# Second attention of a two-block model: the value products stand two groups behind the transposes instead of one

### What does this kernel compute?

```python
def block(args):                       # 128 queries at a time
    qb, bi = args
    s = jnp.einsum('bhqd,bhkd->bhqk', qb, kh, preferred_element_type=jnp.float32) * scale
    q_idx = bi * Q_BLOCK + jnp.arange(Q_BLOCK)
    s = jnp.where(key_idx[None, :] <= q_idx[:, None], s, -jnp.inf)
    p = jax.nn.softmax(s, axis=-1)
    return jnp.einsum('bhqk,bhkd->bhqd', p.astype(vh.dtype), vh)
```

### What was edited?

The number of groups between a transpose and its value product becomes a constant, `LAG`, and is set to 2. The SBUF buffer of turned chunks grows from two to three groups. The two PSUM buffers of the transposes stay, and so do all waits but the index of the one for a free SBUF buffer. After the last tile two groups are mixed.

```diff
+    LAG = 2
...
-        pT = s.sb("pT", [P, 2, 4, P])
+        pT = s.sb("pT", [P, LAG + 1, 4, P])
...
                 for c in range(4 * g, min(4 * g + 4, tile_of[n] + 1)):
-                    mm = pe.matmul(psO[:, n % 2, :], pT[:, u % 2, c % 4, :], v[h % 2][:, c, :],
+                    mm = pe.matmul(psO[:, n % 2, :], pT[:, u % (LAG + 1), c % 4, :], v[h % 2][:, c, :],
                                    start=(c == 0), stop=(c == tile_of[n]))
...
                     turn(n, g)
-                    if first_group[n] + g:
-                        mix(*unit_of[first_group[n] + g - 1])
+                    if first_group[n] + g >= LAG:
+                        mix(*unit_of[first_group[n] + g - LAG])
...
-            mix(*unit_of[-1])
+            for u in range(len(unit_of) - LAG, len(unit_of)):
+                mix(*unit_of[u])
...
             wait(turned, u + 1)
-            if u >= 2:
-                wait(mixed, u - 1)
-            copy(pT[:, u % 2, 0:m, :], psP[:, u % 2, 0:m * P].rearrange("p (m t) -> p m t", t=P)).then_inc(kept[kind[n]], 1)
+            if u > LAG:
+                wait(mixed, u - LAG)
+            copy(pT[:, u % (LAG + 1), 0:m, :], psP[:, u % 2, 0:m * P].rearrange("p (m t) -> p m t", t=P)).then_inc(kept[kind[n]], 1)
```

### Where does the old version spend its time?

How to read it: one execution, slowest core, us unless ns; L and a number is a source line. 1 busy time by engine, 2 the same in 40 slices (tenths; PEclk the granted TensorE clock), 3 DMA queues, 4 the chain that set the end, 5 groups by cost and what they waited for, 6 DMA issues and landing times. The chain is left out here.

```text
span 3838.2 us, 67340 instructions
## 1 busy us (share of the span) xinstructions
PE 3653.8 (95%) x23998; PEld 2467.8 (64%) x23999; DVE 2576.1 (67%) x4774; ACT 1593.3 (42%) x3486; POOL 687.5 (18%) x793
## 2 busy tenths in 40 slices
PE   7999999899999988999999899998999999899998
PEld 5677676655584445888888677776666655555554
DVE  1566676565598866887877477876333576677876
ACT  1122221355563432212221376665333222378886
POOL 0010000100172220212120001101000023323332
PEclk9999999999999999999999999999999999999999
DMA  6132222222525578767674312215221044598984
GB/s 254 69 111 75 80 81 89 76 82 84 147 106 199 174 264 320 224 205 235 197 237 117 111 57 72 65 40 157 71 80 70 23 136 148 198 335 289 348 257 106
DMA packets 223877, 574.72 MB, mean 150 GB/s; under 512 B 24682, under 2 KB 97514, under 8 KB 207774
## 3 DMA queue, kind: packets, MB, share of 16 engines
q1 hardware_dynamic: 174398, 395.90, 29.6%
q0 software_dynamic: 49248, 175.79, 15.4%
HBM read 433.57 MB, written 137.93 MB: 149 GB/s over the span
## 5 line engine op out<-in xcount | busy, mean ns | idle before, releaser
L5065 DVE COPY moe_bu<-moe_wu 128x1024 f32 x480 | 299.9, 698 | 38.2 <-DMA moe_wd<-in_w_down 22.2
L4958 PE MATMUL moe_psU<-moe_wu,shared_weights 128*32 x1280 | 283.3, 379 | 7.0 <-DVE moe_bu L5065 4.5
L4958 PE MATMUL moe_psU<-moe_bu,shared_weights 128*32 128x256 f32 x3840 | 284.6, 379 | 2.1 <-issue 2.1
L5025 ACT ACTIVATE moe_bd<-moe_wd 128x1024 f32 x240 | 235.8, 1049 | 51.7 <-PE moe_psD L4978 50.0
L4253 PE MATMUL inp_psU<-shared_weights,inp_w 128*128 128x256 f32 x1024 | 229.8, 379 | 2.5 <-ACT inp_fm L3991 1.8
L4958 PEld LDWEIGHTS moe_psU<-moe_wu,shared_weights 128*32 128x32 f32 x1280 | 139.2, 110 | 134.9 <-issue 34.2
L4253 PEld LDWEIGHTS inp_psU<-shared_weights,inp_w 128*128 128x128 f32 x1024 | 193.5, 190 | 35.1 <-issue 8.0
L1104 PE MATMUL inp_psU<-inp_hT,inp_w 128*128 128x256 f32 x896 | 196.6, 379 | 0.6 <-DVE inp_tm L901 0.6
L1104 PEld LDWEIGHTS inp_psU<-inp_hT,inp_w 128*128 128x128 f32 x896 | 169.2, 190 | 23.5 <-issue 1.0
L1621 DVE TENSOR_SCALAR_CACHE_REDUCE att_junk<-att_psS,att_snk 128x640 f32<-128x640 f32 x128 | 108.1, 882 | 107.3 <-PE att_psS L1538 107.3
L4958 PEld LDWEIGHTS moe_psU<-moe_bu,shared_weights 128*32 128x32 f32 x3840 | 155.9, 110 | 3.9 <-issue 3.8
(11 more groups left out here) (840 smaller groups left out, 8835.9 us busy)
## 6 DMA issues: line engine op xcount, KB each, us to landing
moe_wu<-in_w_up SPq DMA_DIRECT2D x32, 2048.0 KB
moe_d_w<-in_w_down SPq DMA_DIRECT2D x16, 2048.0 KB, 13.2
moe_wd<-in_w_down SPq DMA_DIRECT2D x32, 1024.0 KB
moe_u_w<-in_w_up SPq DMA_DIRECT2D x15, 2048.0 KB, 13.5
mod_w<-in_w_ada SPq DMA_DIRECT2D x24, 1024.0 KB, 11.4
inp_mod_w<-in_w_mod SPq DMA_DIRECT2D x16, 1024.0 KB, 5.1
xn<-out_xn POOLq DMA_DIRECT2D x32, 512.0 KB, 4.8
shared_weights<-in_w_gate SPq DMA_DIRECT2D x8, 2048.0 KB, 20.4
```

The costliest lines, as they stand in the source:

```text
L4958: mm = pe.matmul(psU[c, f, 0:2 * P], xT[:, p, k, c], w, start=(k == 0), stop=(k == KD - 1), tile_position=(0, g * LOT))
L5025: return act.activation(bd[:, g - 1, f, :].unsqueeze(1), wd[:, bass.ds(slot, 1), f, :], ACT.Copy)
L5065: ins = dve.tensor_copy(bu[:, g - 1, f, c, :].rearrange("p k n -> p (k n)").unsqueeze(1), wu[:, bass.ds(slots[g - 1], 1), f, c, :].rearran ...
```

### How fast was the old version?

| what | before |
|---|---|
| time, median of 3 runs | 3840.1 us (3839.75 to 3847.21) |
| span of the profiled execution | 3838.2 us |
| value products, first to last start | 2653.2 to 3050.2 us |
| TensorE busy in 2650 to 3050 us | 387.2 us |
| VectorE busy in 2650 to 3050 us | 154.7 us |
| ScalarE busy in 2650 to 3050 us | 134.5 us |
| one pass of a value product, 128x128 (mean) | 275 ns |
| copy of a full group, ScalarE / VectorE (mean) | 594 / 690 ns |
| division of a tile (mean) | 351 ns |

### Faster or slower?

New time over old: 1.0068, so slower.

The changed kernel takes 3868.0 us (median of 4 runs, 3867.2 to 3870.6) against 3839.9 us before: 28 us slower, ratio 1.0068 with a 95% interval of 1.0055 to 1.0082. The profiled execution has a span of 3868.9 us; it is the slowest of the four (3870.6 us).

The account below looks back on a forecast made before the run. TensorE was taken to bound the second attention, busy 387.2 of 400.0 us. Division waits 15 us plus changes of head 3 us less copy waits 4.5 us gave about +13 us, taken as +11: 3851 us, range 3840 to 3861.

Parts of the forecast that it names:

- The main cause: First product of a tile on TensorE also waits for VectorE's division of the tile before: 15 us added over 48 tiles.
- the 4.5 us of waits for copies should go: Value products on TensorE come a whole group after their copies out of PSUM, so these waits vanish: 4.5 us saved.
- an estimated 1 us at each change of head: 3 us: At three changes of head the delayed division also holds up VectorE's bound of the next tile: 3 us added.
- The final step: From the sum of about +13 us, the forecast took +11 us because semaphore times could halve it.

### Why was the prediction wrong?

The forecast was slower, and slower it became, but by 28 us where about 11 were predicted (3851 us, 3840 to 3861). The main cause was named and its sum came out; three smaller terms did not.

**Main cause of the measured 28 us: a tile's first value product now waits for the division of the tile before.** With the value products two groups behind, only one turning (the transposes of one group, 0.44 us) stands between a tile's last value product and the next tile's first one; before, the score products stood there as well. The division on VectorE takes 0.35 us and ends 1.28 us after the start of a last product of three chunks, and TensorE's own work in between takes 1.11 us. The trace shows this excess at 44 tiles, at 41 of them with 0.23 to 0.58 us: 11.4 us from the turning to the product, and 3.9 us more because the first weight load of such a product was no longer covered by work that TensorE still had running. These 15.3 us are 55% of the loss; the prediction had 15. That the sums agree so closely is partly luck: the prediction took 48 tiles at 0.31 us on the mean, the trace has 41 at about 0.37 us.

Two runs show that it is the place of the last product and not the distance as such. With the scores moved ahead of the value product in the kernel before, still one group behind and with two buffers, the same waits appear (41 weight loads, 16.7 us with the uncovered loads) and the kernel is slower by a ratio of 1.0070. With the rest of each tile multiplied at once, and two groups behind within the tile, one such wait is left and the loss is gone (ratio 0.9996, 0.9984 to 1.0009). The Trainium skill (TensorE: Matmul & The Clock Gate, Step-by-step: what each phase is for) says that TensorE can pull weight loads ahead of running matmuls; the trace agrees, as in its steady order a product takes 0.89 us, and 1.00 us when its load has to start with it.

The kernel waits for the division of the tile just before although that tile wrote another part of the result's PSUM tile. The likely reason is that both parts lie in one bank. The Trainium skill (PSUM — Partial Sum Buffer, PSUM bank collisions raise a hardware error) says that two engines may not touch one bank on the same partitions at once, even at different addresses. No run here shows a collision, and a first product that does not wait was not tried.

**The step "the 4.5 us of waits for copies should go" failed.** They moved: 4.2 us of waits for the same late copies now stand at the turnings. The copy comes late because ScalarE has an exponential ahead of it, and the PSUM buffers of the turnings are still two, so the turning two groups on needs that copy as much as the product did. The prediction looked only at the value product's wait and not at the turning's. A third SBUF buffer without the distance changed nothing (ratio 0.9999, the same 4.5 us of waits); a third PSUM buffer was not tried.

**The step "an estimated 1 us at each change of head: 3 us" was undersized.** At a change of head VectorE takes the bound of the new tile, which the exponential needs, behind the division of the old one, and that division now waits for a value product behind all the new scores. The two longest waits for the exponential went from 2.5 to 5.1 us, and all of them together, by the starts of the matmuls, from 8.3 to 14.3 us: 6 us. With the bound put ahead of the division the two longest were 3.2 us, and the attention 4.6 us shorter.

**Work at half clock was not in the sum at all.** During each of the two waits of 5.1 us the granted clock fell to half, for 6.8 us, and the matmuls in these stretches lost 4.5 us. The kernel before had none in its attention in the profiled execution. That the clock follows the length of the wait is only argued, and the length alone does not settle it: waits of 3.2 us (bound ahead of the division) and of 3.5 us (scores moved ahead) went with 3.4 us at half clock each, waits of 3.4 us (the rest multiplied at once) with 6.8 us, and with the third buffer alone one of two waits of 2.5 us with 3.4 us and the other with none.

**The final step, taking +11 from a sum of +13** on the ground that semaphores might cost less, went the wrong way. With the terms as measured the sum is 15.3 + 6.0 - 0.3 + 4.5 = 25.5 us, of the 25.7 us by which the attention grew. So of the 17 us that the forecast missed, the clock is 4.5 us, the copies 4.2, the changes of head 3.0 and the last step about 2.5. The other 2 to 3 us of the 28 lie outside the attention and stay open. In the traces the attention starts 1.4 us later after the change and the part behind it is 3.6 us longer (791.6 against 787.9 us), but that part is longer too (792.2 us) in the run with the rest multiplied at once, which is not slower than the kernel before.

### What carries over to other kernels?

Before a product is pushed further behind in a software pipeline, look at who waits for its last part. Here there was little to win, as TensorE waited 12.7 us in an attention of 407 us, and the distance took away the work that had covered the one loop closed through another engine (last product, division, first product). Count every buffer on the way: here the two PSUM buffers kept the copy waits, and the third SBUF buffer did not help. A pipeline may be deep within a tile and still be emptied at its end, ahead of the work that hides the hand-over: so built, this kernel took as long as before the change.

### What did the runs show of the hardware?

A division of 0.35 us between two products of TensorE delays the second one: it starts 0.67 us after the start of the full turning in between, where 0.44 is usual, and then loses another 0.11 us to a weight load that is no longer covered. Over the attention a quarter of the price (3.9 of 15.3 us) thus appears inside the product and not as a wait.

During a wait of 5.1 us the granted clock of TensorE fell to half, 3.1 us before the end of one such wait and 1.0 us before the end of the other, and stayed there for 6.8 us each time. A value product of four chunks at half clock took 1.92 us and not 1.06. Waits of 2.5 us at the same places went with no fall in the profile before the change, and one of the two with 3.4 us at half clock in the run with the third buffer alone.
